# Weight pieces stored as two blocks of 4 KB rows instead of one block of 8 KB rows

### Which function is being tuned?

```python
D_MODEL, SEQ, HEAD_DIM, N_HEADS, N_KV = 2048, 512, 64, 32, 4
Q_DIM, KV_DIM, D_FF = 2048, 256, 5632

def reference(x, ...):
    q, k, v = split(x @ a_w_in)                 # 2048 x 2560
    y = swa_sink_attention(q, k, v) @ a_w_out   # 2048 x 2048; window 128, ALiBi, a sink per head
    x = layer_norm(ALPHA * x + y)
    g, u = split(x @ ffn_w_gate_up)             # 2048 x 11264
    return layer_norm(ALPHA * x + (silu(g) * u) @ ffn_w_down)   # 5632 x 2048
```

### Which lines change?

The host stores each piece as two blocks of 128 rows of 1,024 float32 (4 KB) instead of one block of 128 rows of 2,048 (8 KB). The load of a piece reads both blocks with one instruction and puts them side by side in the slot, so that the slot holds what it held before. In the source a partition's second half now lies 512 KB behind its first. The number of load instructions, the bytes and everything behind the load are unchanged.

```diff
--- before.py
+++ after.py
@@ -23,6 +23,8 @@
 BANK = 512
 PIECE_COLS = 4 * BANK
 
+RUN = 2 * BANK
+
 
 
 
@@ -99,7 +101,8 @@
             whole = w_dn[4 * piece.chunk + piece.part]
         else:
             whole = w_end[piece.part]
-        return whole[:, piece.at:piece.at + piece.cols]
+        n = piece.at // RUN
+        return whole[n:n + piece.cols // RUN].rearrange("r p c -> p r c")
 
     with ExitStack() as ctx:
         def sb(name, shape, dt=F32, scope=ctx):
@@ -237,7 +240,8 @@
                     sp.wait_ge(w_used, KV_END + 1)
                 if i >= RAW:
                     sp.wait_ge(w_used, i - RAW + 1)
-                sp.dma_start(raw[:, i % RAW, 0:piece.cols], source(piece)).then_inc(raw_in[i % RAW], 16)
+                sp.dma_start(raw[:, i % RAW, 0:piece.cols].rearrange("p (r c) -> p r c", c=RUN), source(piece))\
+                  .then_inc(raw_in[i % RAW], 16)
                 if i == O_END + RAW + 1:
 
                     sp.wait_ge(w_used, O_END + 1)
@@ -739,21 +743,20 @@
     ff_chunks = w_dn.shape[0] // BANK
     last = w_dn.shape[0] - BANK
 
+    def in_runs(pieces):
+        return np.ascontiguousarray(pieces.reshape(-1, P, PIECE_COLS // RUN, RUN).transpose(0, 2, 1, 3))
+
     shared = {
 
-        "w_kv": np.ascontiguousarray(w_in[:, Q_DIM:].reshape(4, 4, P, BANK).transpose(0, 2, 1, 3))
-        .reshape(4, P, PIECE_COLS),
-
-        "w_q": np.ascontiguousarray(w_in[:, :Q_DIM].reshape(8, 2, P, KVH // 2, 2, BANK).transpose(3, 0, 2, 1, 4, 5))
-        .reshape(-1, P, PIECE_COLS),
-        "w_out": np.asarray(inputs["a_w_out"])[0].reshape(-1, P, PIECE_COLS),
-
-        "w_gu": np.ascontiguousarray(w_gu.reshape(2, 8, P, 2, ff_chunks, BANK).transpose(4, 1, 2, 0, 3, 5))
-        .reshape(-1, P, PIECE_COLS),
-        "w_dn": w_dn[:last].reshape(-1, P, PIECE_COLS),
-
-        "w_end": np.ascontiguousarray(w_dn[last:].reshape(2, 2, P, 2, 2, BANK).transpose(4, 0, 2, 1, 3, 5))
-        .reshape(-1, P, PIECE_COLS),
+        "w_kv": in_runs(np.ascontiguousarray(w_in[:, Q_DIM:].reshape(4, 4, P, BANK).transpose(0, 2, 1, 3))),
+
+        "w_q": in_runs(w_in[:, :Q_DIM].reshape(8, 2, P, KVH // 2, 2, BANK).transpose(3, 0, 2, 1, 4, 5)),
+        "w_out": in_runs(np.asarray(inputs["a_w_out"])[0]),
+
+        "w_gu": in_runs(w_gu.reshape(2, 8, P, 2, ff_chunks, BANK).transpose(4, 1, 2, 0, 3, 5)),
+        "w_dn": in_runs(w_dn[:last]),
+
+        "w_end": in_runs(w_dn[last:].reshape(2, 2, P, 2, 2, BANK).transpose(4, 0, 2, 1, 3, 5)),
         "sinks": np.ascontiguousarray(np.repeat(np.asarray(inputs["a_sinks"])[0].reshape(-1, 2).T, T, axis=0)),
         "ln1": np.ascontiguousarray(np.stack([np.asarray(inputs[n])[0, 0].reshape(2, KD // 2, P).transpose(2, 1, 0)
                                               for n in ("ln_g", "ln_b")], axis=1)).reshape(P, 2, KD),
```

### What does the profiler show before the change?

One profiled execution on the slowest core, in us unless ns is written; L12 is line 12 of the kernel. 1 busy time (PEld: TensorE's weight loads), 2 busy tenths in 40 slices (PEclk: granted clock), 3 DMA queues, 4 the chain that ended last, 5 costly groups with the idle time before them and its releaser, 6 DMA issues.

```text
span 547.0 us, 3832 instructions; the slowest of 8 cores (537.3 to 547.0 us)
## 1 busy us (share of the span) xinstructions
PE 395.7 (72%) x1648; PEld 127.2 (23%) x1648; DVE 35.5 (6%) x113; ACT 31.9 (6%) x80; POOL 24.7 (5%) x46
## 2 busy tenths in 40 slices
PE   0899989966750799997877777777566666576574
PEld 0343436312210244322112112111121111121121
DVE  0000324004000000000000000000000000000003
ACT  0000313200010000000000000000000000000010
POOL 2780000000000000000000000000000000000000
PEclk9999999998995698888888887889999999999998
DMA  7999999999999999999999999999999999999961
GB/s 236 340 339 339 338 347 315 346 341 347 328 345 339 335 337 339 345 345 344 336 336 346 332 343 339 337 341 341 343 336 342 340 331 343 340 341 334 346 226 49
DMA packets 25368, 178.65 MB, mean 327 GB/s; under 512 B 3076, under 2 KB 3204, under 8 KB 3848
## 3 DMA queue, kind: packets, MB, share of 16 engines
q1 hardware_dynamic: 24920, 178.29, 95.7%
q10 hardware_dynamic: 432, 0.12, 0.1%
HBM read 177.87 MB, written 0.52 MB: 326 GB/s over the span
## 4 chain that ended last, share of the span: by engine, by line
DMA 76%; PE 20%; DVE 2%; ACT 1%; issue 0%; SPq 0%; DVEq 0%
DMA raw<-in_w_gu 50%; PE ps L539 10%; DMA raw<-in_w_out 6%; DMA raw<-in_w_end 6%; DMA ln_rows<-in_ln 6%; DMA raw<-in_w_dn 6%; PE ps L524 3%; DMA raw<-in_w_kv 2%; PE ps L548 2%; PE ps L529 1%; ACT prob L311 1%; PE ps L560 1%; PE ps L653 1%; PE ps L568 1%; PE ps L597 0%
## 5 line engine op out<-in xcount | busy, mean ns | idle before, releaser
L539 PE MATMUL ps<-raw,x1t 128*64 128x512 f32 x704 | 184.7, 657 | 68.3 <-DMA raw<-in_w_gu 67.3
L548 PE MATMUL ps<-raw,hm 128*64 128x512 f32 x320 | 85.0, 655 | 26.4 <-DMA raw<-in_w_dn 26.4
L539 PEld LDWEIGHTS ps<-raw,x1t 128*64 128x64 f32 x704 | 49.7, 146 | 201.3 <-DMA raw<-in_w_gu 114.3
L548 PEld LDWEIGHTS ps<-raw,hm 128*64 128x64 f32 x320 | 22.1, 144 | 80.2 <-issue 48.3
L548 PE MATMUL ps<-raw,o_cols 128*64 128x512 f32 x128 | 30.9, 602 | 7.0 <-DMA raw<-in_w_out 7.0
L539 PE MATMUL ps<-raw,xo 128*64 128x512 f32 x128 | 29.4, 598 | 0.0
L524 PE MATMUL ps<-raw 128*128 128x512 f32 x32 | 16.9, 675 | 15.4 <-DMA raw<-in_w_kv 15.4
L341 ACT ACTIVATE gu_rows<-ps 128x512 f32<-128x512 f32 x11 | 6.6, 597 | 347.1 <-PE ps L539 347.1
L474 DVE TENSOR_TENSOR hm<-sg,ps 128x256 f32<-128x256 f32 x11 | 4.6, 421 | 340.3 <-ACT sg L348 340.3
L281 POOL TENSOR_SCALAR bias<-dist 64x192 f32<-64x192 f32 x32 | 21.9, 684 | 14.1 <-DMA ln<-in_ln 11.6
L653 PE MATMUL ps<-ln_rows,pick 4*128 4x512 f32 x8 | 5.9, 819 | 20.9 <-DMA ln_rows<-in_ln 20.9
(11 more groups left out here) (74 smaller groups left out, 105.6 us busy)
## 6 DMA issues: line engine op xcount, KB each, us to landing
raw<-in_w_gu SPq DMA_DIRECT2D x88, 1024.0 KB, 34.2
raw<-in_w_dn SPq DMA_DIRECT2D x40, 1024.0 KB, 33.9
raw<-in_w_q SPq DMA_DIRECT2D x16, 1024.0 KB, 33.4
raw<-in_w_out SPq DMA_DIRECT2D x16, 1024.0 KB, 34.0
raw<-in_w_kv SPq DMA_DIRECT2D x4, 1024.0 KB, 16.9
raw<-in_w_end SPq DMA_DIRECT2D x3, 1024.0 KB, 33.1
raw<-in_x_halo SPq DMA_DIRECT2D x1, 1024.0 KB, 10.6
raw<-in_w_end SPq DMA_DIRECT2D x2, 512.0 KB, 30.1
```

The costliest lines, as they stand in the source:

```text
L539: step = nc.tensor.matmul(ps[half(h), bank, :], lhs(piece.part, b), slot[:, columns(2 * b + h)], start=first, stop=last)
L548: step = nc.tensor.matmul(ps[half(h), Y_BANKS[m], :], lhs, slot[:, columns(2 * h + m)], start=first, stop=last)
```

### What were the times without the change?

| what | value |
|---|---|
| time, median of 3 runs | 546.69 us (542.71 to 547.65) |
| profiled execution, its own time | 549.06 us |
| its span on the slowest core | 547.0 us (the cores: 537.3 to 547.0) |
| TensorE matmul busy | 395.7 us (72%) |
| VectorE, ScalarE, GpSimd busy | 35.5, 31.9, 24.7 us |
| moved by DMA on that core | 178.65 MB, mean 327 GB/s |

### What was expected?

The prediction took the kernel to be bound by its weight stream: 176.2 MB at 340 GB/s are 518 us, plus 29 us for start and tail, unchanged from 547.0. It forecast 545 us, range 531 to 558.

### Faster or slower?

New time over old: 1.0187, so slower.

The kernel became slower: 556.52 us (555.55 to 556.66, 4 runs) against 546.04 us (542.71 to 547.65, 4 runs), a ratio of 1.0187 with a 95% interval of 1.0153 to 1.0222. The profiled execution took 556.59 us, its slowest core 554.6 us. In the two profiled executions the eight cores spanned 537.3 to 547.0 us before and 550.9 to 554.6 us after; their median went from 540.4 to 552.6 us. That is 12.2 us for these two. Over more executions, 19 of the kernel before and 4 of the kernel after, the median core went from 541.8 to 552.7 us, 10.9 us, close to the 10.5 us of the time.

What follows compares the result with a forecast made beforehand.

Steps and rivals of the forecast that it cites:

- What bounds the kernel: Weight stream: DMA holds 76% of the last-ending chain, near 340 GB/s; the end moves only with the stream's rate.
- The issue keeps up: Issue of a piece: twice the packets to describe, estimated under 1 us, against 3.08 us per piece of streaming.
- A shorter queue costs nothing: Load queue: fewer pieces may be queued ahead, but the stream stays busy as long as one is.
- if the rate is a limit of the memory and not of the packets, the time stays: Weight stream: a memory limit leaves the time at 546 us; chance of the same time 0.44.
- the forecast's sum: Whole kernel: 176.2 MB at 340 GB/s are 518 us, plus 29 us unchanged for start and tail.
- The other side: DMA engines: unhidden fixed packet cost, 1,344 more packets each at an assumed 10 ns, 13 us, making 560 us; chance 0.25.
- the case of a faster kernel: Weight stream: each per cent of rate is worth 5.2 us; 350 GB/s would end at 532 us; chance 0.31.

### Why the prediction missed the direction

The forecast was 545 us, no change, with a range of 531 to 558 us; the measured 556.5 us lies near the upper end of the range, but 10.5 us above the kernel before, where the forecast had it 1 us below.

**What bounds the kernel: right.** It was said that the weight stream sets the end and that the end moves only with its rate. The rate fell from 340 to 332 GB/s, 2.3%, with the DMA's share of the time at 1.00 in both kernels, and in the profiled executions the median span of the cores grew by 12.2 us. Nothing points to TensorE or its clock: the granted clock was 0.82 and 0.93 in the two long stretches, against 0.81 and 0.93, and the fastest kernel of all, with packets of 16 KB, had 0.85 and 0.80.

**The issue keeps up: right.** Describing twice the packets did not hold up the stream. The shortest issue of a gate-and-up piece went from 438 to 472 ns, against 3.1 us per piece, and some seven pieces were under way at any time.

**A shorter queue costs nothing: right.** It was said that fewer pieces might be queued ahead and that the stream stays busy as long as one is. A piece lands 22.9 us after its issue instead of 34.2. The kernel with large packets, held to seven pieces under way, lands them in 22.0 us and takes 545.06 us, no more than the 546.31 us without that limit.

**The failed step: "if the rate is a limit of the memory and not of the packets, the time stays".** This was made the likeliest case, and a cost per packet was left out of the forecast's sum; the rows behind it were a steady rate and a DMA share of 1.00, and both look the same when the time that engines spend on packets is the limit. What the runs showed is that the durations of the packets fill the time of the 16 engines (that is a share of 1.00), and that each packet costs about 9 ns beside its bytes: 159 ns for 4 KB and 309 ns for 8 KB when nothing holds them up. On top of that come about 75 ns of waiting per 8 KB, and they are the same with packets of 4, 8 and 16 KB. Had the memory set a fixed rate, the waiting would have shrunk by what the packets cost more. It did not shrink, so the cost went into the time: 1,336 more packets on each engine at 9.2 ns are 12.3 us. (The forecast counted 1,344; it overlooked that the last piece is loaded in two halves, whose rows had 4 KB before.) In the times themselves the price is a little lower, about 8 ns: the slowest core took 10.5 us more.

**The other side was named, with its price.** The strongest way to a slower kernel was said to be a fixed cost per packet that the engines do not hide, 13 us at an assumed 10 ns, which makes 560 us. That is what happened, with 8 to 9 ns. It was given a chance of 0.25, and its 10 ns were called an assumption; that they came so near was luck, as no row was given for them. They need not have been assumed: the trace of the kernel before already holds 388 packets of 4 KB per core, mostly of the activations and of the two half pieces at the end, and their most frequent duration is 159 ns, beside 309 ns for the 8 KB packets. Two of the small against one of the large give the 9 ns without any run, and the packets of 4 bytes in that trace last 9 ns each. Whether the waiting would hide the 9 ns the trace before could not tell; that took the runs. For the case of a faster kernel, given 0.31 at 350 GB/s, no mechanism was named, and none showed.

**The main cause of the outcome is the number of packets.** With the weights stored as before and only the packets halved, the kernel takes 555.63 us (1.0148, interval 1.0076 to 1.0220) at 332 to 333 GB/s, almost the rate of the change; so the two places in the source cost little or nothing. With packets of 2 KB it takes 577.99 us, with packets of 16 KB 542.49 us. Size of packet and time go together over the four sizes: 542.5, 546.3, 556.5 and 578.0 us for 16, 8, 4 and 2 KB.

The Trainium skill, on the page "DMA: Bandwidth & Descriptors", section "Why small descriptors are slow (HBM only)", names a fixed overhead of about 3 cycles per packet inside a DMA engine. With the 850 MHz of the same page that would be 3.5 ns, an estimate, and 4.7 us for this change; the traces show a fixed cost per packet too, but about 9 ns of it, and the measurement decides. The Trainium skill, on the page "HBM Reference", section "Specifications (TRN2)", gives about 358 GB/s as a core's share of the memory when both cores of a pair stream; no run here came to it, the highest rate over a long stretch being 345 GB/s.

What the 75 ns of waiting per 8 KB are was not tried. That they come from the eight cores sharing the memory is only a guess. Nor is it known what takes the 9 ns, or whether it is taken in the engine itself.

### What carries over to other kernels?

A DMA share of 1.00 at a steady rate does not tell whether the memory or the number of packets sets the rate. Look at the durations of the single packets: two of the smaller size less one of the larger is the price of a packet, and times the added packets on one engine it is what the change can cost; here 9 ns times 1,336 are 12 us. That is the cost if the waiting stays as it was, which only a run can show; here it stayed, and the kernel took 10.5 us more. Where a stream bounds the kernel, keep the run of bytes that is contiguous both in the source and in the slot as long as the layout allows; 8 KB instead of 4 KB was worth 1.9%, and 16 KB instead of 8 KB another 0.7%.

### What did the runs show of the hardware?

- The unhindered duration of a packet follows one line over the sizes: 9 ns for 4 bytes and 84, 159, 309 and 611 ns for 2, 4, 8 and 16 KB, that is about 9 ns and 27 bytes per ns. Sixteen engines that never waited would move 424 GB/s with packets of 8 KB (16 x 8,192 B / 309 ns) and 412 GB/s with 4 KB (16 x 4,096 B / 159 ns), an estimate from these durations.
- The waiting goes by bytes and not by packets: 73 to 75 ns per 8 KB at every size. Of small packets a smaller share is held up: 81% of the 4 KB packets and 65% of the 8 KB packets are within 3 ns of their most frequent duration.
- The length of an issue told of the queue and not of the work. The median issue of a gate-and-up piece took 2,722 ns in the kernel before and 328 ns for the same load when at most seven pieces were under way (shortest, median and longest in ns):

```profile
L242 SPq DMA_DIRECT2D raw<-in_w_gu x88: 327/328/332, 105.5 to 492.3; - x88
```
